# A two-layer hybrid backbone step: convolution taps in PSUM, the decay projection earlier in one bank, GLA heads apart by bank, half-size GpSimd subtractions

## The diff under test

The convolution accumulates in PSUM banks 4 and 5 for 90 of 124 taps, two channel tiles at a time. The low-rank chunk is computed before the two output-gate chunks, and the decay projection follows at pieces 10 to 13 through bank 6 alone, evacuated by ScalarE. The GLA products of even and odd heads go to separate banks, in alternating order; the first product is done once and doubled in the copy. GpSimd's subtraction is two instructions of 512 columns. The attention's maximum is negated by the reduction itself, and the scale moves into the copy of q.

```diff
-IN_CHUNKS = ([(C_CG, 256), (C_CA, 256), (C_CG + 256, 256), (C_CA + 256, 256), (C_GG, 256), (C_GG + 256, 256),
-              (C_LR, 2 * RANK), (C_GQ, 256), (C_GK, 256), (C_GV, 256), (C_GV + 256, 256),
+IN_CHUNKS = ([(C_CG, 256), (C_CA, 256), (C_CG + 256, 256), (C_CA + 256, 256), (C_LR, 2 * RANK),
+              (C_GG, 256), (C_GG + 256, 256), (C_GQ, 256), (C_GK, 256), (C_GV, 256), (C_GV + 256, 256),
...
+TAP_OPS = TAPS * CT
+PSUM_TAPS = 2 * TAPS + 2 * 14
...
+def score_place(hh, tt):
+
+    return (hh % 2, 2 * tt + hh // 2) if tt < 2 else (2, 2 * (hh % 2) + hh // 2)
...
-                    nc.gpsimd.tensor_tensor(m["w_lo"][:, s % SPL], m["w_raw"][:, s % RAW], m["w_hi"][:, s % SPL].bitcast(F32),
-                                            ALU.subtract).then_inc(lo_ready.sem, 1)
+                    for part in (slice(0, 512), slice(512, 1024)):
+                        low = nc.gpsimd.tensor_tensor(m["w_lo"][:, s % SPL, part], m["w_raw"][:, s % RAW, part],
+                                                      m["w_hi"][:, s % SPL, part].bitcast(F32), ALU.subtract)
+                    low.then_inc(lo_ready.sem, 1)
...
-                def even_heads_done(ins, n):
-
-
-                    ins.then_inc(even_heads.sem, 1)
-                    pe.wait_ge(*even_heads.at(l, n))
...
+                        pe.wait_ge(*tap.at(l, PSUM_TAPS))
                         pe.wait_ge(*pair_read[1].at(l, 4))
                         pe.wait_ge(*pair_read[0].at(l, 5))
-                    for odd in range(2):
-                        for tt in range(NT):
-                            for hh in (odd, odd + 2):
-                                out = heads(4 + tt)[hh]
-                                if i < 0:
-                                    mm(out, part("gqk", 1, hh, tt), part("gqk", 0, hh, tt), start=True, stop=False)
-                                    ins = mm(out, part("gqk", 1, hh, tt), part("gqk", 0, hh, tt), start=False, stop=True)
-                                else:
-                                    f = f"fac{i % 2}"
-                                    ins = mm(out, part(f, 1, hh, tt), part(f, 0, hh, tt), start=True, stop=True)
-                        if odd == 0:
-                            even_heads_done(ins, i + 2)
+                    f = "gqk" if i < 0 else f"fac{i % 2}"
+
+                    for turn, (even, odd) in enumerate(((2, 0), (0, 1), (1, 2))):
+                        if turn == 2:
+                            pe.wait_ge(*last_even.at(l, i + 2))
+                        for ht in range(2):
+                            for hh, tt in ((2 * ht, even), (2 * ht + 1, odd)):
+                                bank, slot = score_place(hh, tt)
+                                ins = mm(ps[:, 4 + bank, P * slot:P * slot + P], part(f, 1, hh, tt), part(f, 0, hh, tt),
+                                         start=True, stop=True)
+                                if (hh, tt) == (2, 2):
+                                    ins.then_inc(last_even.sem, 1)
...
-                    pe.wait_ge(*copied.at(l, 3 * (LEVELS + 1)))
-                    for hh in (0, 2, 1, 3):
-                        ins = mm(heads(4 + d)[hh], part(f, 1, hh, kt), part(f, 0, hh, qt), start=True, stop=True)
-                        if hh == 2:
-                            even_heads_done(ins, LEVELS + 2 + d)
+                    pe.wait_ge(*copied.at(l, 3 * (LEVELS + 1) + d))
+                    for hh in range(H):
+                        ins = mm(ps[:, 4 + hh % 2, P * (hh // 2):P * (hh // 2) + P], part(f, 1, hh, kt), part(f, 0, hh, qt),
+                                 start=True, stop=True)
...
-                    if s == 17:
-
-                        pe.wait_ge(*pair_read[0].at(l, 4))
-                        pe.wait_ge(*wa_in.at(l, 32))
-                        pe.wait_ge(*small_v.at(l, 3))
-                        pe.wait_ge(mod_row.sem, MSETS * l + 2)
-                        for i in range(4):
-                            ins = mm(ps[:, 4 + i, 0:T], m["wa"][:, i // 2, P * (i % 2):P * (i % 2) + P], m["lrT"][:],
-                                     start=True, stop=True)
-                        ins.then_inc(z_done.sem, 1)
-                    if s == 19:
+                    if 10 <= s < 14:
+
+                        i = s - 10
+                        if i == 0:
+                            pe.wait_ge(*pair_read[0].at(l, 3))
+                            pe.wait_ge(*wa_in.at(l, 32))
+                            pe.wait_ge(*small_v.at(l, 3))
+                        else:
+                            pe.wait_ge(*zb.at(l, i))
+                        mm(ps[:, 6, 0:T], m["wa"][:, i // 2, P * (i % 2):P * (i % 2) + P], m["lrT"][:], start=True, stop=True
+                           ).then_inc(z_done.sem, 1)
+                    if s == 20:
...
-                    act.wait_ge(*mx_v.at(l, 2 * (u + 1)))
+                    act.wait_ge(*mx_v.at(l, u + 1))
...
-                    if s == 21:
+                    if 14 <= s < 18:
+                        i = s - 14
+                        act.wait_ge(*z_done.at(l, i + 1))
+                        fn(m["fac1"][:].rearrange("p a b c d -> p (a b) (c d)")[:, i, :], ps[:, 6, 0:T], ACT.Identity,
+                           bias=m["prm"][:, R_BA + i:R_BA + i + 1]).then_inc(zb.sem, 1)
+                    if s == 18:
...
-                    for i in range(taps_done[0], min(taps_done[0] + n, TAPS * CT)):
-                        w, ct = i // CT, i % CT
-                        src, acc, wt = m["conv_in"][:, ct, w:w + AW], m["conv_acc"][:, ct, :], m["cw"][:, i:i + 1]
+                    upto = min(taps_done[0] + n, TAP_OPS)
+                    for i in range(taps_done[0], upto):
+                        half, w, c = i // (2 * TAPS), i // 2 % TAPS, i % 2
+                        ct = 2 * half + c
+                        src, wt = m["conv_in"][:, ct, w:w + AW], m["cw"][:, w * CT + ct:w * CT + ct + 1]
+                        kept, held = m["conv_acc"][:, ct, :], ps[:, 4 + c, 0:AW]
+                        to = held if i < PSUM_TAPS - 2 and w < TAPS - 1 else kept
+                        if i >= 2:
+                            dve.wait_ge(*tap.at(l, i - 1))
                         if w:
-                            dve.wait_ge(*tap.at(l, i - CT + 1))
-                            v.scalar_tensor_tensor(acc, src, wt, acc, ALU.mult, ALU.add).then_inc(tap.sem, 1)
+                            v.scalar_tensor_tensor(to, src, wt, held if i < PSUM_TAPS else kept, ALU.mult, ALU.add
+                                                   ).then_inc(tap.sem, 1)
                         else:
-                            v.tensor_scalar(acc, src, wt, column(R_CB + ct), ALU.mult, ALU.add).then_inc(tap.sem, 1)
-                    taps_done[0] = min(taps_done[0] + n, TAPS * CT)
+                            v.tensor_scalar(to, src, wt, column(R_CB + ct), ALU.mult, ALU.add).then_inc(tap.sem, 1)
+                    taps_done[0] = upto
...
+
+                    if i == 0:
+                        taps(24)
                 dve.wait_ge(*keys_t.at(l, 1))
                 done(v.tensor_copy(m["ckT"][:], ps[:, 6, :].rearrange("p (a b) -> p a b", a=H)), small_v, 3)
-                taps(8)
+                taps(12)
+                dve.wait_ge(*piece_used.at(l, 10))
+                done(v.tensor_copy(m["lrT"][:], pair[0][0:2 * RANK, 0, :]), pair_read[0], 3)
+                taps(13)
 
                 for i in range(2):
                     dve.wait_ge(*gg_sig.at(l, i + 1))
                     g = m["gg"][:, 2 * i:2 * i + 2, :]
-                    done(v.tensor_tensor(g, g, pair[i], ALU.mult), pair_read[i], 3)
-                    taps(12)
-                dve.wait_ge(*piece_used.at(l, 14))
-                done(v.tensor_copy(m["lrT"][:], pair[0][0:2 * RANK, 0, :]), pair_read[0], 4)
-                taps(12)
+                    done(v.tensor_tensor(g, g, pair[1 - i], ALU.mult), pair_read[1 - i], 3 + i)
+                    taps(13)
 
                 lam = m["lam"][:].rearrange("p (a b) d -> p a b d", b=2)
                 dve.wait_ge(*ctx_in.at(l, 64))
                 done(v.tensor_tensor(lam[:, :, 0, :], lam[:, :, 0, :], lam[:, :, 1, :], ALU.mult), lam_v)
                 done(v.tensor_reduce(m["lam2"][:, 0:2], lam[:, :, 0, :], AX_X, ALU.add), lam_v)
-                taps(12)
-
 
...
-                            v.tensor_copy(dst, src).then_inc(copied.sem, 1)
+                            v.tensor_scalar(dst, src, 2.0, None, ALU.mult).then_inc(copied.sem, 1)
...
+                taps(PSUM_TAPS - taps_done[0])
                 copy_level(-1)
                 multiply(0)
                 multiply(1)
                 mod_in_place(MSETS * l + 1, 7)
                 for i in range(2, ROUNDS):
                     build(i)
-                    taps(10)
+                    taps(5)
...
-                    done(v.tensor_reduce(mx[:, 0:2], ps[:, 4:6, 0:n], AX_X, ALU.max), mx_v)
```

(57 more changed lines are left out.)

## What the kernel has to compute

```python
h = rmsnorm(x, lw['norm1_g']) * (1.0 + sc1) + sh1
proj = h @ lw['w_in']
gq, gk, gv, gg, glr, cu, dq, dk, dv, gates = jnp.split(proj, SPLIT_IDX, axis=-1)
# GLA: decays from a low-rank projection, 4 heads, key width 64, both directions
log_a_f = jax.nn.log_sigmoid((lr_f @ w_a2[0] + b_a[0]).astype(F32)) / GLA_TEMP
attn = jnp.einsum('bihk,bjhk,bijhk->bhij', qc, kc, jnp.exp(rel))
# convolution branch: 31 taps, depthwise over 512 channels
y = a * jax.nn.sigmoid(gate)
y = lax.conv_general_dilated(y, w[:, None, :], window_strides=(1,), padding=[(CONV_PAD, CONV_PAD)],
                             dimension_numbers=('NWC', 'WIO', 'NWC'), feature_group_count=CONV_CH) + b
# differential attention: two softmaxes for each head
s = jnp.einsum('bqhtd,bkhtd->bhtqk', qi, k).astype(F32) * scale
p = jax.nn.softmax(s, axis=-1)
w = p[:, :, 0] - lam * p[:, :, 1]
```

## The kernel as it stood

| | before |
|---|---|
| median of three runs | 1633.07 us |
| profiled execution, its own time | 1631.79 us |
| its span | 1630.0 us |
| TensorE matmul busy | 1512.3 us (93%) |
| VectorE busy | 739.9 us (45%) |
| ScalarE busy | 582.2 us (36%) |
| GpSimd busy | 747.3 us (46%) |
| VectorE busy, 220 to 260 us | 39.72 of 40 us |
| TensorE busy, 140 to 180 us, and granted clock there | 32.81 of 40 us, 0.84 |
| the same, 180 to 220 us | 39.83 of 40 us, 0.99 |
| wait of TensorE for the prompt keys (L744) | 5.4 us, 2 times |
| wait of TensorE for the low-rank copy (L1384) | 4.9 us, 2 times |

### One profiled run, no edit

The page is one execution under the profiler, slowest core; times in us unless marked ns, Lnnn a source line. Parts: engine busy times, 40 slices in busy tenths (PEclk is TensorE's granted clock), DMA queues, the critical chain, the costliest instruction groups (busy, mean ns, idle before and its releaser), DMA issues.

```text
span 1630.0 us, 21622 instructions
## 1 busy us (share of the span) xinstructions
PE 1512.3 (93%) x8701; PEld 1388.4 (85%) x8701; DVE 739.9 (45%) x1023; ACT 582.2 (36%) x769; POOL 747.3 (46%) x292
## 2 busy tenths in 40 slices
PE   5899888989899899999989989899999989999998
PEld 2788788878888799999978789787888879999997
DVE  2478999144472412110043989942456441212002
ACT  2423332345543433332242233224446243333321
POOL 0453455333364355555535435632334526555551
PEclk8899899999999999999999989999999999999999
DMA  8662223222364444533337413232224624433431
GB/s 325 205 222 74 66 77 91 75 71 79 120 225 171 147 154 159 170 122 122 119 99 261 156 53 91 72 88 68 78 78 176 224 78 130 130 123 123 129 123 46
DMA packets 154346, 208.58 MB, mean 128 GB/s; under 512 B 8460, under 2 KB 134408, under 8 KB 148104
## 3 DMA queue, kind: packets, MB, share of 16 engines
q1 hardware_dynamic: 154248, 207.22, 39.1%
HBM read 204.05 MB, written 3.15 MB: 127 GB/s over the span
## 4 chain that ended last, share of the span: by engine, by line
PE 65%; DVE 26%; ACT 4%; issue 2%; DMA 1%; SPq 1%; DVEq 0%; ACTq 0%
PE ps L573 19%; PE ps L575 19%; PE ps L574 19%; DVE conv_acc L1327 9%; PE ps L546 2%; DVE t L1291 2%; DVE fac L1457 2%; DVE attn L1468 1%; DVE h_lo L1297 1%; DMA mod_w<-in_w_mod_dram 1%; PE ps L538 1%; PE ps L660 1%; DVE prefix L1408 1%; DVE fac L1434 1%; DVE mx L1558 1%
## 5 line engine op out<-in xcount | busy, mean ns | idle before, releaser
L505 POOL TENSOR_TENSOR w_lo<-w_raw,w_hi 128x1024 fp32r<-128x1024 f32 x288 | 747.1, 2597 | 853.8 <-ACT w_hi L1015 853.8
L573 PE MATMUL ps<-h_hi,w_hi 128*128 128x384 f32 x1600 | 557.8, 349 | 29.7 <-DVE h_lo L1297 24.7
L1015 ACT ACTIVATE w_hi<-w_raw 128x1024 fp32r<-128x1024 f32 x288 | 304.0, 1057 | 730.7 <-PE ps L575 685.7
L575 PE MATMUL ps<-h_hi,w_lo 128*128 128x384 f32 x1600 | 543.1, 339 | 0.0
L574 PE MATMUL ps<-h_lo,w_hi 128*128 128x384 f32 x1600 | 543.1, 339 | 0.0
L573 PEld LDWEIGHTS ps<-h_hi,w_hi 128*128 128x128 f32 x1600 | 306.9, 192 | 65.0 <-issue 53.1
L574 PEld LDWEIGHTS ps<-h_lo,w_hi 128*128 128x128 f32 x1600 | 307.0, 192 | 1.7
L575 PEld LDWEIGHTS ps<-h_hi,w_lo 128*128 128x128 f32 x1600 | 306.4, 192 | 0.0
L1327 DVE SCALAR_TENSOR_TENSOR conv_acc<-conv_in,cw,conv_acc 128x399 f32<-128x399 f32 x240 | 179.0, 817 | 0.3
L1608 DVE TENSOR_TENSOR sq<-sq,ps 128x768 f32<-128x768 f32 x22 | 21.0, 954 | 274.3 <-PE ps L575 274.3
L573 PE MATMUL ps<-act_hi,w_hi 128*128 128x384 f32 x352 | 120.3, 342 | 2.3 <-issue 2.3
(11 more groups left out here) (228 smaller groups left out, 1688.6 us busy)
## 6 DMA issues: line engine op xcount, KB each, us to landing
w_raw<-in_w_in_dram SPq DMA_DIRECT2D x112, 512.0 KB, 3.6
w_raw<-in_w_ffn_in_dram SPq DMA_DIRECT2D x88, 512.0 KB, 3.5
mod_wd<-in_w_mod_dram SPq DMA_DIRECT2D x24, 1024.0 KB, 6.3
w_raw<-in_w_ffn_out_dram SPq DMA_DIRECT2D x44, 512.0 KB, 3.7
mod_wg<-in_w_mod_dram SPq DMA_DIRECT2D x16, 1024.0 KB, 6.2
w_raw<-in_w_branch_dram SPq DMA_DIRECT2D x24, 512.0 KB, 3.4
mod_w<-in_w_mod_dram SPq DMA_DIRECT2D x8, 1024.0 KB, 14.0
w_raw<-in_w_out_dram SPq DMA_DIRECT2D x16, 512.0 KB, 5.1
```

The costliest lines, as they stand in the source:

```text
L505: nc.gpsimd.tensor_tensor(m["w_lo"][:, s % SPL], m["w_raw"][:, s % RAW], m["w_hi"][:, s % SPL].bitcast(F32), ALU.subtract).then_inc(lo_rea ...
L573: mm(out, hi[:, at:at + P], rhs[0][:, k, :], start=start, stop=False)
L575: ins = mm(out, lo[:, at:at + P], rhs[0][:, k, :], start=False, stop=stop)
L1015: fn(m["w_hi"][:, s % SPL, :], m["w_raw"][:, s % RAW, :], ACT.Copy).then_inc(hi_ready.sem, 1)
```

## Timing with the edit

Run time went down by 5.2%.

| | before | after |
|---|---|---|
| median | 1633.68 us (1627.2 to 1637.35, 4 runs) | 1547.58 us (1546.43 to 1548.23, 4 runs) |
| ratio to before | | 0.9476, 95% interval 0.9445 to 0.9507 |
| span of the profiled execution | 1630.0 us | 1546.2 us |
| TensorE matmul busy | 1512.3 us | 1455.1 us |
| TensorE not busy (span less busy) | 117.7 us | 91.1 us |

The kernel is 86 us faster, almost twice the 44 us that were forecast. Of the 83.8 us between the two spans, TensorE is busy for 57.2 us less and not busy for 26.6 us less.

The account below looks back on a forecast made before the run. TensorE, busy for 93% of the span, was taken as the bound, so time could come only from its idle stretches, work or clock. Savings of 22 + 5 + 19 + 3 - 5 = 44 us gave 1589 us, range 1568 to 1612.

Parts of the forecast that it names:

- TensorE's own work: In GLA, 0.8 us less on each of 14 levels, plus whole-tile products and a first product done once: 19 us.
- TensorE's clock: In GLA, the low clock behind the 7.1 us wait for factors recovers once that wait is shortened: about 5 us.
- GpSimd's halved instructions: Splitting GpSimd's subtraction into two instructions was priced at zero.
- the one stretch with 0.84: The stretch behind the 7.1 us wait for factors, granted clock 0.84, expected to recover about 5 us.
- TensorE's waits: 22 us saved from GLA waits for VectorE, about 3 in attention, against about 5 of new waits.
- the four old ones: Waits for rope products (14.0 us), decay factors (12.5), prompt keys (5.4), low-rank copy (4.9): 22 of 36.8 us saved.
- The priced rivals: PSUM taps take 0.70 us or more, stalling the first product in both layers: about 1640 us; slower by over 1%, 0.03.
- the block of SBUF taps that the forecast took as unhindered: A block with SBUF taps at 0.55 us against 1.08 in another, the difference read as GpSimd working on SBUF.
- The softmax instruction: In attention, one small instruction fewer per unit gains about 3 us.

## Looking back

### Why the prediction was right in direction and too small by half

The kernel went from 1633.7 to 1547.6 us; 1589 was forecast, with 1568 as the fastest likely time. The direction and the two mechanisms (VectorE relieved, TensorE's small products faster) were right. Two terms of the sum failed by their size, TensorE's own work and its clock; one was put at zero without a reason, GpSimd's halved instructions; and the terms were added as if each stood by itself, while the TensorE part alone gave 7 us and not its 35. The main cause of the 86 us is that both limits of the GLA stage were moved at once. Between the second and the seventh level VectorE was busy for 68.2 of 69.7 us before, with TensorE close behind at 63.5; after, the same stretch takes 55.6 us with 55.3 and 53.9 busy. With only the TensorE part put into the kernel before (separate banks, alternating heads, first product once) the kernel took 1622.3 us against 1629.1, a gain of 7. With only that part taken out of the kernel after it took 1585.2 against 1629.1, a gain of 44. Together they gave 86 (1547.6 against 1633.7), 35 more than the two gains.

The 83.8 us between the two profiled spans divide into three terms, which are held against the forecast here:

- TensorE's own work: forecast 19 us, measured 34.8. This is the first term that was mis-sized. In each layer seven levels fell from 3.26 to 1.61 us, two whole-tile products from 1.48 to 0.71, and the first product from 5.9 to 1.61 if the clock is full, together 17.4 us. The forecast allowed a saving of 0.8 us a level and leaned on two score matmuls with alternating row halves and banks, 0.49 us for 4 records, at most 0.12 each. By that bound a level would save only 0.4 us; the rest was judgement. The interval holds the start and the end of a burst, and in a run of 24 records the rate is 0.067 each. One record lasts 0.28 us by mean at full clock in either order, so twice as many are under way at a time when the heads alternate between the two row halves. The Trainium skill, "TensorEngine Tiling (Array Packing)", section "Restrictions and Gotchas", states that different row tiles write to different PSUM banks and cannot access one bank at the same time. No run here let both halves write one bank at once, and none separates the order of the heads from their banks: measured are 3.26 us with the even heads first, a wait and the odd heads in the same banks, and 1.61 with both changed.
- TensorE's clock: forecast 5 us, measured about 22, the second mis-sized term. TensorE's busy time fell by 57.2 us, of which 34.8 are work; the other 22.4 are the same instructions at a higher granted clock. The clock row agrees: 1630.0 x (1 - 0.967) = 53.8 us before and 1546.2 x (1 - 0.981) = 29.4 after, idle time included, 24.4 less. The size is rough, as the mean clock of the kernel before ranged from 0.964 to 0.970 over its runs, 10 us by the same product. The forecast counted the one stretch with 0.84, and from it only a part. In the first layer before, low clock is seen behind three waits: behind 7.1 us for factors until about 181 us of the trace, behind 4.6 us for the rope products until 239, and behind 2.7 us for the prompt keys until 283, with matmuls at intervals of 0.32 us instead of 0.17 behind the first and the last. Behind the waits of 1.2 us (rope products) and 2.5 us (low-rank copy) the granted clock stayed at 1.00. After, the only long wait in these stages is the one in front of the first product: the stretches from the second level to the state product have 1.00, where they had 0.98 and 0.95.
- TensorE's waits: forecast 22 in the GLA stage and 3 in attention less 5 of new ones, 20 together; measured 26.6. This term was nearly right in total, but by two errors that cancel, which is luck. The new wait in front of the first product, for the 90 taps that must leave the banks, is 15.3 us, not 5, and the four old ones fell from 36.8 to 3.5 us, by 33.3 instead of 22.

The priced rivals: that a PSUM tap might cost 0.70 us or more did not come, it cost 0.55 us, less than the 0.58 estimated. The SBUF tap was dearer in the forecast (0.85 us) than in the trace (179.0 us for 240, 0.75), so 90 PSUM taps freed 20 us of VectorE a layer and not 24: with all taps in SBUF and nothing else changed VectorE was busy for 670.2 us instead of 629.5. The 0.55 us of the block of SBUF taps that the forecast took as unhindered did not mean that GpSimd was away: its subtraction began under these taps and took 6.77 us instead of 2.6 by mean, so there GpSimd lost the time. The same kernel with all taps in SBUF took 1578.8 us, so the accumulator in PSUM is worth 31. But it is worth that through its place as well: with SBUF taps spread late, 10 to a level, the second to seventh level took 70.9 us again, with VectorE busy for 70.5, and the kernel 1581.6 us.

GpSimd's halved instructions were priced at zero, and this was wrong: with whole instructions again the kernel took 1561.9 us, 14 more. VectorE's busy time rose by 58 us, with no instruction more. The largest group, the low parts in the feed-forward stage, has two SBUF inputs and went from 31.6 back to 55.9 us, where TensorE does not wait for it; the rope products, where it does, went from 7.4 to 16.2, and TensorE's wait behind them from 3.5 to 8.7. A group of the same size with one input in PSUM took 954 ns an instruction in both. This fits a VectorE instruction with two SBUF inputs waiting for the running GpSimd instruction, which is now half as long; but the multiplications by q and k, with two SBUF inputs as well, did not grow (1.87 to 1.75 us), and why is open. The halves make GpSimd itself slower (797.5 us busy against 716.4), which cost nothing, as TensorE waited for none of its results. The softmax instruction was priced at 3 us and is worth about 5 (1553.1 us with it back, a size near the spread between the comparisons; TensorE's wait for the attention weights then is 11.3 us against 7.1).

The terms can't be added from single reversals: TensorE part 37.6, PSUM taps 31.2, GpSimd 14.3, softmax 5.5 make 88.6 us against 86.1 measured. These are differences of medians; by the ratios to the kernel before, run beside each, they are 41, 35, 18 and 7, together 100. The TensorE part put in alone gives 7, not 38. The forecast summed its terms as if each stood by itself. It could do this without a loss here only because the change relieved both engines in the same stretch. What is not separated by any run is the early decay projection: it could not be put back with the accumulator in banks 4 and 5, and it stayed in all variants of the kernel after, so the 44 us contain it.

### What to carry to other kernels

Where two engines are nearly full in the same stretch (68.2 and 63.5 of 69.7 us here), price a change by both: relieving one alone gave 7 and 44 us, relieving both gave 86. Take the rate of small matmuls from a long run of them, not from a burst of four, and count the low clock behind every wait that will go, not only in the stretch with the lowest figure. Many VectorE instructions with two SBUF inputs paid here for the length of GpSimd's instructions beside them: give one operand to PSUM, and try to cut the GpSimd instruction where nothing waits for it, even if GpSimd becomes slower by it.

### What the runs showed of the hardware that was not expected

Matmuls of 64 rows and 128 columns in float32, in alternating row halves and separate banks, ran at 1.61 us for 12 (24 records) against 3.26 with the even heads first, a wait and the odd heads in the same banks: a factor of 2.0, the wait between them included. A VectorE instruction on two numbers a partition took 0.67 to 0.79 us by mean in kernels with GpSimd's subtractions beside it, against 0.17 with none running; the longest took 2.2 us beside a subtraction of 1024 columns and 1.1 beside one of 512, and ended 0.02 to 0.04 us behind its end. Cutting GpSimd's subtraction in two raised GpSimd's busy time by 11% (716.4 to 797.5 us, all else equal) and took 58 us of VectorE's busy time away. The profile attributed the wait for the taps to "issue", although it ended 0.09 us behind the last tap.
